# Attention's output product in three fp32r passes instead of one fp32 product

**Profiler page.** One profiled execution on the slowest core, in us unless ns is written; L12 is line 12 of the kernel. 1 busy time (PEld: TensorE's weight loads), 2 busy tenths in 40 slices (PEclk: granted clock), 3 DMA queues, 4 the chain that ended last, 5 costly groups with the idle time before them and its releaser, 6 DMA issues.

```text
span 1150.6 us, 15944 instructions
## 1 busy us (share of the span) xinstructions
PE 1067.8 (93%) x6773; PEld 513.5 (45%) x6774; DVE 316.6 (28%) x610; ACT 192.2 (17%) x356; POOL 12.1 (1%) x35
## 2 busy tenths in 40 slices
PE   8999999999989988888999999998988888889887
PEld 6999887333333333333333333333333333333336
DVE  5989597211111111111111111111111111111137
ACT  5554243101000000000001111100000000000024
POOL 2000000000000000000000000000000000000000
PEclk9999999999999999999999999999999999999999
DMA  9845576999999999999999999999999999999980
GB/s 298 260 147 220 194 298 253 396 427 427 428 428 428 428 429 428 428 428 428 428 428 428 426 427 427 427 426 428 427 427 428 428 428 428 428 427 428 429 359 37
DMA packets 52835, 439.93 MB, mean 382 GB/s; under 512 B 5019, under 2 KB 23987, under 8 KB 27572
## 3 DMA queue, kind: packets, MB, share of 16 engines
q1 hardware_dynamic: 52500, 438.19, 91.7%
q10 hardware_dynamic: 288, 1.05, 0.2%
HBM read 438.17 MB, written 1.05 MB: 382 GB/s over the span
## 4 chain that ended last, share of the span: by engine, by line
PE 51%; DMA 44%; issue 2%; DVE 1%; ACT 1%; POOL 0%; POOLq 0%; DVEq 0%
DMA ring_low<-in_w_up 42%; PE bank L374 21%; PE bank L730 9%; PE bank L395 7%; PE bank L828 2%; DMA ring_low<-in_w_ple_gate 2%; PE bank L405 2%; PE bank L341 2%; PE bank L854 2%; PE bank L1033 1%; PE bank L891 1%; ACT wide L463 1%; PE bank L382 1%; PE bank L360 1%; PE bank L758 0%
## 5 line engine op out<-in xcount | busy, mean ns | idle before, releaser
L374 PE MATMUL bank<-ring_low,wide 128*64 128x512 f32 x2000 | 450.8, 597 | 46.3 <-DMA ring_low<-in_w_up 42.6
L374 PEld LDWEIGHTS bank<-ring_low,wide 128*64 128x64 f32 x2000 | 138.3, 137 | 337.3 <-issue 239.8
L395 PE MATMUL bank<-ring_high,wide 128*64 128x512 f32 x1024 | 226.8, 595 | 21.3 <-ACT wide L463 21.3
L440 DVE TENSOR_SCALAR wide<-bank 128x512 f32<-128x512 f32 x32 | 22.1, 691 | 458.8 <-PE bank L374 458.8
L395 PEld LDWEIGHTS bank<-ring_high,wide 128*64 128x64 f32 x1024 | 70.7, 137 | 155.9 <-issue 127.6
L730 PE MATMUL bank<-x_parts_r,w_parts_r 128*128 128x256 f32 x480 | 87.8, 285 | 0.0
L444 DVE TENSOR_SCALAR wide<-bank 128x512 f32<-128x512 f32 x32 | 22.1, 691 | 220.7 <-PE bank L374 220.7
L730 PEld LDWEIGHTS bank<-x_parts_r,w_parts_r 128*128 128x128 f32 x480 | 74.7, 192 | 1.5 <-issue 1.5
L457 ACT ACTIVATE wide<-bank 128x256 f32<-128x256 bf16 x32 | 12.2, 382 | 348.7 <-PE bank L351 348.7
L730 PE MATMUL bank<-x_parts_r,ring_parts 128*128 128x256 f32 x240 | 67.8, 283 | 0.0
L405 PE MATMUL bank<-wide 64*128 64x512 f32 x256 | 63.9, 616 | 0.2 <-ACT wide L468 0.2
(11 more groups left out here) (254 smaller groups left out, 692.8 us busy)
## 6 DMA issues: line engine op xcount, KB each, us to landing
ring_high<-in_w_down SPq DMA_DIRECT2D x64, 2048.0 KB, 21.8
ring_low<-in_w_up SPq DMA_DIRECT2D x64, 2048.0 KB, 25.6
ring_low<-in_w_gate SPq DMA_DIRECT2D x61, 2048.0 KB, 24.4
ring_low<-in_w_in SPq DMA_DIRECT2D x18, 1024.0 KB, 8.8
wide<-in_w_o SPq DMA_DIRECT2D x2, 2048.0 KB, 10.6
ring_low<-in_w_ple_gate SPq DMA_DIRECT2D x4, 1024.0 KB, 24.3
ring_low<-in_w_attn_out SPq DMA_DIRECT2D x1, 2048.0 KB, 7.7
ring_low<-in_w_conv_out SPq DMA_DIRECT2D x1, 2048.0 KB, 8.2
```

The lines of the kernel that those rows point to most:

```text
L374: last = nc.tensor.matmul(dst[n * 64:(n + 1) * 64, :], xT[:, GROUP * c + kk, :], at[:, col + n * HALF:col + (n + 1) * HALF], start=False, ...
L395: last = nc.tensor.matmul(bank_y[n * 64:(n + 1) * 64, :], hT[:, k % 4, (k // 4) * 64:(k // 4 + 1) * 64], ring_slot(slot)[:, kk * D + n * H ...
L440: nc.vector.tensor_scalar(g_clip, bank_g[:, :], SWIGLU_LIMIT, None, ALU.min).then_inc(s["gclip_ready"], 1)
```

**Old kernel.**

| what | value |
|---|---|
| median of three runs | 1152.45 us (1152.35 to 1152.79) |
| the profiled execution | 1152.39 us, span 1150.6 us |
| TensorE matmul busy | 1067.8 us (93%) |
| VectorE, ScalarE, GpSimd busy | 316.6, 192.2, 12.1 us |
| bytes read | 438.17 MB, 382 GB/s over the span |
| DMA rate in the middle slices | 427 to 429 GB/s |
| granted TensorE clock | 0.995 |
| attention's output product, first and second half | start at 136.06 and 143.94 us |
| convolution's output product | starts at 150.85 us |

**Computes.**

```python
xn = rmsnorm(h, norm_mix[i])
proj = xn @ w_in[i]                       # q, k, v, forget logits, conv input, gates
attn = fox_attention(q, k, v, log_f)      # (1, 256, 512)
branch_a = attn @ w_attn_out[i]           # (256, 512) @ (512, 1024): the change
branch_c = conformer_conv(conv_in, ...)   # conv, LayerNorm, silu, then @ w_conv_out, the same size
merged = jax.nn.sigmoid(g_attn) * branch_a + jax.nn.sigmoid(g_conv) * branch_c
h = h + merged @ w_o[i]
h = h + moe_ffn(rmsnorm(h, norm_ffn[i]), ...)   # 32 experts: gate, up and down, 1024 x 1024 each
h = h + jax.nn.sigmoid(rmsnorm(h, norm_ple[i]) @ w_ple_gate[i]) * (p[i] @ w_ple_proj[i])
out = rmsnorm(h, norm_final)
```

**Change tried.** The attention output (`attn_high`, `attn_low`) and its weights (`ao_high`, `ao_low`) are split into a high and a low part, and each product of the first branch becomes three fp32r products. ScalarE rounds the weights in units 4 and 5 and the attention output in pairs of units. GpSimd subtracts the weights' high part, VectorE that of the attention output. The high part of the weights lies where the first down chunk of the first expert lies, in `ring_high`; so `load_first(4)` moves from ahead of the output weights to behind `load_first(1)`, which waits for `branch_a`. The high part of the attention output lies in a place of `reg_f` for a kept gate tile, whose load now waits for `branch_a` too. The new semaphore names are left out of the diff.

```diff
--- before.py
+++ after.py
@@ -82,7 +82,7 @@

         with ExitStack() as front:
             w_parts_r = front.enter_context(nc.sbuf_tensor("w_parts_r", [P, 4, 2048], FR))
-            front.enter_context(nc.sbuf_tensor("between_parts", [P, 2, 2048], F32))
+            ao_high_r = front.enter_context(nc.sbuf_tensor("ao_high_r", [P, 2, 2048], FR))
             x_parts_r = front.enter_context(nc.sbuf_tensor("x_parts_r", [P, 2, KD, T], FR))
             ring_parts = front.enter_context(nc.sbuf_tensor("ring_parts", [P, FRONT, 2048], FR))
         with ExitStack() as front:
@@ -95,6 +95,11 @@
             w_o_high_6 = front.enter_context(nc.sbuf_tensor("w_o_high_6", [P, 2, D], FR))
             front.enter_context(nc.sbuf_tensor("between_merged", [P, 1024 + 2176], F32))
             merged_r = front.enter_context(nc.sbuf_tensor("merged_r", [P, 2, KD, T], FR))
+        with ExitStack() as front:
+            front.enter_context(nc.sbuf_tensor("under_attn", [P, 32768 + 7168], F32))
+            attn_low_r = front.enter_context(nc.sbuf_tensor("attn_low_r", [P, KA, T], FR))
+            front.enter_context(nc.sbuf_tensor("over_attn", [P, 2176 + 4096 + 512], F32))
+            attn_high_r = front.enter_context(nc.sbuf_tensor("attn_high_r", [P, KA, T], FR))
         wide = sb("wide", [P, 8192], F32)
         ring_high = sb("ring_high", [P, 4, 2048], F32)
         ring_low = sb("ring_low", [P, FRONT, 2048], F32)
@@ -471,6 +476,19 @@

             return bank[(2 if hh else 4) + u % 2]

+        def ao_low(pool, half):
+
+            slot = AO_SLOT + half
+            pool.wait_ge(s["ao_high"], half + 1)
+            nc.gpsimd.tensor_tensor(ring_parts[:, slot, :], ring_low[:, slot, :], ao_high_r[:, half, :],
+                                    ALU.subtract).then_inc(s["ao_low"], 1)
+
+        def attn_low(dve, k):
+
+            dve.wait_ge(s["attn_high"], k + 1)
+            nc.vector.tensor_tensor(attn_low_r[:, k, :], attn_sb[:, k, :], attn_high_r[:, k, :],
+                                    ALU.subtract).then_inc(s["attn_low"], 1)
+
         def attention_at(u):
             return attn_sb[:, u // 2, (u % 2) * P:(u % 2 + 1) * P]

@@ -555,7 +573,6 @@
                 sp.wait_ge(s["block_done"], FRONT + slot + 2)
                 sp.dma_start(ring_low[:, slot:slot + 2, :].rearrange("p s (k n) -> p (s k) n", n=D),
                              src[0].rearrange("(k p) n -> p k n", p=P)).then_inc(got, 16)
-            load_first(4)
             sp.wait_ge(s["block_done"], FRONT + 2 * 3 + 2)
             load_first(3)
             sp.wait_ge(s["block_done"], NB)
@@ -567,7 +584,7 @@
             for part in range(3):
                 for m, bias in enumerate((b_gate, b_up)):
                     sp.dma_start(bias_in[part * E:(part + 1) * E, m * D:(m + 1) * D], bias[0]).then_inc(bias_dma, 16)
-            for c in (0, 1, 2):
+            for c in (0, 1, 4, 2):
                 if c == AO_SLOT // 2:
                     sp.wait_ge(s["branch_a"], 1)
                     sp.dma_start(p_sb, p[0, 0].rearrange("(t p) d -> p t d", p=P)).then_inc(p_dma, 16)
@@ -575,7 +592,7 @@
                     sp.wait_ge(s["branch_c"], 4)
                 load_first(c)

-            places_free = [(MID + 1, 1, "cum_parts", 3), (MID + 1, 0, "bias_ready", 1), (MID + 3, 0, "wo_done", WO_DONE),
+            places_free = [(MID + 1, 1, "branch_a", 1), (MID + 1, 0, "bias_ready", 1), (MID + 3, 0, "wo_done", WO_DONE),
                            (MID + 1, 2, "wo_done", WO_DONE), (MID, 0, "wo_done", WO_DONE), (MID, 1, "parts_ready", NT)]
             for e, n, done, count in places_free:
                 first_tile, tiles, place = kept_gate[e][n]
@@ -663,6 +680,8 @@
             const(nc.gpsimd.memset(reg_f[:, 0:512], 0.0))
             assert n[0] == N_CONST, n[0]

+            for half in range(2):
+                ao_low(pool, half)
             power("ln_step", 4, stat[:, 28:30], stat[:, 26:28], "ln_pow")
             power_rows(1)
             power_rows(2)
@@ -824,16 +843,26 @@
                         if m == 0:
                             if k == 0:
                                 pe.wait_ge(got, 16)
+                            if mat == 0:
+                                pe.wait_ge(s["ao_low"], k // 2 + 1)
                             pe.wait_ge(s[ready], counts[k])
-                        last = nc.tensor.matmul(bank[first_bank + m // 2][:, (m % 2) * T:(m % 2 + 1) * T],
-                                                out_mat(mat)[:, k, m * P:(m + 1) * P], rows[:, k, :],
-                                                start=k == 0, stop=k == KA - 1)
+                        if mat == 0:
+                            low = ring_parts[:, AO_SLOT:AO_SLOT + 2, :].rearrange("p s (k n) -> p (s k) n", n=D)
+                            w = [ao_high_r[:].rearrange("p s (k n) -> p (s k) n", n=D), low]
+                            x_ = [attn_high_r, attn_low_r]
+                            products = [(w[0], x_[0]), (w[0], x_[1]), (w[1], x_[0])]
+                        else:
+                            products = [(out_mat(mat), rows)]
+                        for q, (wp, xp) in enumerate(products):
+                            last = nc.tensor.matmul(bank[first_bank + m // 2][:, (m % 2) * T:(m % 2 + 1) * T],
+                                                    wp[:, k, m * P:(m + 1) * P], xp[:, k, :], start=k == 0 and q == 0,
+                                                    stop=k == KA - 1 and q == len(products) - 1)
                     if m % 2 and done == "branch_c":
                         last.then_inc(s[done], 1)
                 if done == "branch_a":
                     last.then_inc(s[done], 1)

-            branch(4, 0, attn_sb, ao_dma, "attn_ready", (2, 4, 6, 8), "branch_a", conv_to_channels)
+            branch(4, 0, attn_sb, ao_dma, "attn_low", (1, 2, 3, 4), "branch_a", conv_to_channels)
             pe.wait_ge(s["block_out"], NB)
             branch(0, 1, silu_out, co_dma, "silu_ready", (1,) * KA, "branch_c")
             pe.wait_ge(s["merge_step"], 4)
@@ -1128,6 +1157,10 @@
                 act.wait_ge(s["pv_done"], u + 1)
                 nc.scalar.activation(attention_at(u), bank[7][:, 0:P], ACT.Copy).then_inc(s["attn_ready"], 1)

+            def attn_high(k):
+                act.wait_ge(s["attn_ready"], 2 * k + 2)
+                nc.scalar.activation(attn_high_r[:, k, :], attn_sb[:, k, :], ACT.Copy).then_inc(s["attn_high"], 1)
+
             for u in range(8):
                 nk = (u % 2 + 1) * P
                 act.wait_ge(s["row_max"], u + 1)
@@ -1149,7 +1182,14 @@
                                      ACT.Copy).then_inc(s["probsT_ready"], 1)
                 if u:
                     take_attention(u - 1)
+                if u and u % 2 == 0:
+                    attn_high(u // 2 - 1)
+                if u in (4, 5):
+                    act.wait_ge(ao_dma, 16)
+                    nc.scalar.activation(ao_high_r[:, u - 4, :], ring_low[:, AO_SLOT + u - 4, :],
+                                         ACT.Copy).then_inc(s["ao_high"], 1)
             take_attention(7)
+            attn_high(KA - 1)

             def out_high(q):
                 act.wait_ge(wo_dma[q // 2], 16)
@@ -1492,6 +1532,9 @@
                     low_part(dve, FIRST_GATE + 1 + u)
                 softmax_scale(u)
                 convolve(TAPS_FIRST + TAPS_UNIT * u, TAPS_UNIT)
+                if u in (3, 5, 7):
+                    attn_low(dve, (u - 3) // 2)
+            attn_low(dve, KA - 1)
             ln_stats()
             ln_apply()
             for m in range(4):
```

More of the change, by code:

```diff
@@ L302, in build_block @@
             block_done block_out forget_done f_neg f_exp f_ln f_steps f_sum cum_steps cum_parts z_ready
-            conv_step scores_done row_max probs_exp probs_norm rows_recip probs_turned probsT_ready pv_done attn_ready
+            conv_step scores_done row_max probs_exp probs_norm rows_recip probs_turned probsT_ready pv_done attn_ready attn_high attn_low ao_high ao_low
             conv_turned ln_step ln_pow ln_ready ln_back silu_arg silu_ready gates_sig
```

**Estimate beforehand.** From about 206 us the weight stream was taken to set the pace, so only an earlier front could help; 1152.45 less a gain of 0.45 gave about 1152.0 us, range 1149.8 to 1153.5 us.

**Outcome.** The kernel now needs 0.71% more time.

The changed kernel takes 1160.56 us, median of six runs (1156.42 to 1163.35), against 1152.28 us of the kernel before, measured in the same six rounds (1150.60 to 1152.79). The ratio is 1.0071, with a 95% interval from 1.0059 to 1.0082: slower by 0.7%, where 1152.0 us and no visible difference were forecast. The profiled execution took 1163.35 us (span 1161.1 us), so it is the slowest of the six; its granted clock is 0.991.

A forecast was written before the change was run, and what follows sets the result against it.

The forecast's parts named there:

- The product in three passes gets cheaper by 2.6 us: Attention output's product on TensorE: 96 three-pass products take 11.4 us against 13.98 us, 2.6 us less.
- the next product waits for the convolution rows: VectorE finishes the activated convolution rows at 149.2 us, so the next product starts near 149.3; TensorE gains 1.5 us.
- only 0.4 to 0.5 us come through to the end: ScalarE's step at 181.71 us moves only to GpSimd's power result, about 181.3; the following VectorE chain gains 0.4 to 0.5.
- The moved chunk of 2 MB is absorbed by a standstill of the stream: First down chunk, about 4.9 us of stream, goes out before branch C ends, absorbed by the standstill from 174 to 178 us.
- the strongest way to a slower kernel: Moved chunk not absorbed, whole 4.9 us comes back: 1157 us; any slowdown over 0.2% had chance 0.09.
- ScalarE's roundings delay the softmax, but TensorE has room: ScalarE's two roundings of 1.9 us delay the softmax of later heads, where TensorE has room.
- GpSimd has over 10 us for its subtractions: GpSimd's subtractions for the weights' low parts have over 10 us available; no cost was added for them.
- the sum: The forecast's total for the whole kernel: 1152.45 - 0.45, about 1152.0 us.

**Why the prediction was wrong.**

The forecast was 1152.0 us (1149.8 to 1153.5), as good as no change; measured were 1160.56 us, 8.3 us above the 1152.28 us of the kernel before. The main cause is GpSimd's two subtractions of the weights' high part: beside each, one VectorE step of the softmax was held to the subtraction's end, for 3.4 and 3.9 us, and TensorE waited for the softmax. With only these subtractions moved to VectorE, behind its last convolution taps, the kernel took 1151.33 us.

- **The product in three passes gets cheaper by 2.6 us, but the next product waits for the convolution rows, so it starts near 149.3 us: right, but for the size of the saving.** The product takes 12.0 instead of 13.9 us, a saving of 1.9 us. The difference is hidden: with the subtractions on VectorE the next product started at 149.41 us, still behind a wait of 0.37 us for those rows, where it had started at 150.85.
- **Of this only 0.4 to 0.5 us come through to the end, because a chain on VectorE and ScalarE stays: right in its size.** With the subtractions on VectorE, ScalarE's step that had waited for TensorE came to wait for GpSimd's power result, as said, but moved only from 181.71 to 181.48 us; the other half of the gain came later, where VectorE's first router step began at 186.21 instead of 186.70 us. In the same run the last addition of the mixers began at 188.29 instead of 188.78 us, and the stretch from the fetch of the output weights to the stream of the second expert was 69.75 instead of 70.24 us. The kernel's ratio to before was 0.9990, with an interval from 0.9980 to 0.9999.
- **The moved chunk of 2 MB is absorbed by a standstill of the stream: right.** Moved alone, it left the time at 1151.71 us, a ratio of 1.0000. It was also named as the strongest way to a slower kernel, with 1157 us; the kernel got slower another way.
- **ScalarE's roundings delay the softmax, but TensorE has room: right.** With them in place and the subtractions off GpSimd, VectorE waited 1.14 us for ScalarE, and TensorE not at all for the softmax.
- **"GpSimd has over 10 us for its subtractions": this step failed.** As a deadline it holds: the subtractions took 4.57 and 4.94 us and were done some 15 us before the product needed them. But it treats GpSimd as an engine by itself. Beside them a VectorE tensor_scalar on two columns took 4.03 us instead of 0.17, and a pair on 256 columns 4.00 instead of 0.62, each held to the end of the subtraction. Both stand in the softmax that TensorE waits for. The seventh unit's probabilities had been ready 4.3 us before TensorE took them, and VectorE lost 7.3. The term was taken as 0; it was 4.6 us of waits in TensorE's chain.
- **The clock is missing in the sum.** The second wait left TensorE idle for 3.1 us, and then it ran at 1.2 instead of 2.4 GHz for some 6 us: the last projection block took 8.0 us instead of 5.85. With the wait filled by throwaway products the clock stayed full, that stretch was 2.8 us shorter, and the kernel took 1156.20 us.

Between the marks in the traces of the kernel before and of the changed kernel (from the fetch of the first up chunk to the stream of the second expert) the changed one takes 9.1 us longer. That is 4.6 us of waits, 2.8 us of low clock behind them, and 1.9 us of a second piece at low clock at 198 to 205 us (71.87 against 69.96 us in the run with the wait filled), less 0.3 us of gain. The medians differ by 8.3 us. The traced execution of the changed kernel was its slowest, with a span 10.5 us longer: it was 1.35 us ahead at the first mark, with a clock of 1.00 instead of 0.91 in the first 20 us, and lost 2.7 us behind the last one.

The Trainium skill, page "SBUF — State Buffer", section "Who interferes with whom", says that VectorE and GpSimd share one pair of SBUF ports as an exclusive lock held for a whole instruction, and that VectorE contends for it with a fast-mode tensor_scalar and with any instruction that has two SBUF inputs against a GpSimd instruction that reads SBUF. The traces agree: the tensor_scalar on two columns waited 3.9 us, and put as a scalar_tensor_tensor with two SBUF inputs it took the same 4.03 us, while a reduction from PSUM and a reciprocal of one SBUF tensor weren't held. One row looks like an exception: VectorE's own subtraction with two SBUF inputs, at 122.30 us, took its usual 0.42 us, although GpSimd's row starts at 122.21. That the held tensor_scalar ran in a fast mode, no row shows.

What stays open: the low clock at 198 us, and another near the end. The first came in both traces in which the clock had already fallen at 130 us (71.87 and 71.86 us between the later marks) and in none of the four others. Those two also had a clock of 1.00 in their first 20 us, but so had the trace with the chunk moved alone, which kept its clock at 198 us. Why it falls there no run tells, so that the 1.9 us follow from GpSimd's subtractions is not shown. The profiled run of the changed kernel had a mean clock of 0.84 from 1104 to 1112 us, the kernel before 1.00; but the kernel with the subtractions on VectorE had 0.90 there too, in its slowest run. It may be part of the spread of the changed kernel (1156.4 to 1163.4 us) and is put down to no part of the change either.

**What to carry to other kernels.**

Work given to GpSimd isn't free because GpSimd is idle: for the rest of a GpSimd subtraction a VectorE tensor_scalar, tensor_tensor or scalar_tensor_tensor on SBUF stood still here, so look at which VectorE instruction comes next and who waits for it. Two subtractions of 2.25 us on VectorE, put where it was idle, were cheaper than two of 4.6 and 4.9 us on GpSimd in the middle of a chain of short operations. And price a wait of TensorE not only by its length: here 3.1 us idle brought 2.8 us more at half clock.

**What the runs showed of the hardware that was not expected.**

- The same fp32 subtraction of 128 x 2048 takes 4.57 to 4.95 us on GpSimd and 2.25 us on VectorE (4.49 us for two).
- A VectorE instruction of 0.17 us took 4.03 us beside a GpSimd subtraction; the trace books that as busy time. One-tensor and two-tensor forms were held alike.
- It goes the other way too, it seems: the second subtraction, in which a VectorE subtraction of 0.42 us falls at its start (122.30 us), took 4.94 us and the first 4.57; the difference of 0.37 us is about that instruction's length. The two other kernels with GpSimd's subtractions show the same (4.95 and 4.88 against 4.58 us). No run isolates this.
